# Encoder layer with 32 experts on eight cores: sixteen experts cast to bf16 ahead of time instead of twelve, and no barrier before the expert stage

## The edit

The diff changes five things. `PRE` names 16 experts instead of 12, and `CAST_A` places 36 quarter casts in the projections instead of 27: one each in tiles 4 to 7, 28 in tiles 8 to 23 (the halves in `n + 0.5` are a second cast within the tile), and 4 in tiles 24 to 31. `CAST_B` has one more, and six are issued in `pool_C` behind the load of expert 2. The first barrier goes: M begins on each engine as C ends, and loads of late casts wait for a semaphore. The token weights are worked out behind `place`, and one product of the table goes from VectorE to GpSimd. In `act_C` the copies of tile 14 go ahead of the norm of tile 15.

```diff
-    PRE = (0, 1, 2, 3, 7, 10, 13, 16, 19, 22, 25, 28)
-    CAST_A = tuple(range(5, 32))
+    PRE = (0, 1, 2, 3, 5, 8, 10, 12, 15, 17, 19, 21, 24, 26, 28, 30)
+    CAST_A = tuple(sorted([4, 5, 6, 7] + list(range(8, 24)) + [n + 0.5 for n in range(8, 24) if n % 4 != 3] + [25, 27, 29, 31]))
     CAST_G = (2, 5, 8, 11, 13)
-    CAST_B = tuple(range(1, 48, 3))
+    CAST_B = tuple(range(1, 48, 3)) + (47,)
...
+        c_cast, CAST0 = c_win, 48
...
+        NCC = 4 * len(PRE)
+        LATE = next(x for x in PRE if 4 * PRE.index(x) + 4 > NCA)
+        assert LATE > NBUF
...
+                    for m in range(NCA):
+                        if CAST_A[m] == n + 0.5:
+                            cast(e, m, c_pre)
...
-                    cast(e, NCA + CAST_G.index(k), c_pre)
+                    cast(e, NCA + CAST_G.index(k), c_cast)
...
-                    cast(e, NCG + CAST_B.index(n // 2), c_pre)
+                    cast(e, NCG + CAST_B.index(n // 2), c_cast)
...
-                e.wait_ge(d_op, s + 4)
+                e.wait_ge(d_op, s + 3)
+                if s == 0:
+                    e.wait_ge(pl_ov, 2 * NX + 5)
...
+            def turned(j):
+                if j > 1:
+                    e.wait_ge(p_rt, j - 1)
+                for half in range(2):
+                    e.wait_ge(p_tu, 2 * j + half + 1)
+                    e.activation(out=u2Tf[j % 2][:, half * 4:half * 4 + 4, :].rearrange("p c t -> p (c t)"), in_=pf[4 + half][:, :], func=AF.Copy).then_inc(a_u2T, 1)
...
+                if n == NTO - 1:
+                    turned(n - 1)
...
+                if 0 < n < NTO - 1 or n == NTO:
+                    turned(n - 1)
...
+            def token_weights(n):
...
-                e.tensor_tensor(out=rhs_t[:, :, 0, :], in0=r_eq, in1=across(trib[:, 574:606], NCL), op=ALU.mult).then_inc(d_op, 1)
...
+            token_weights(62)
...
-            e.wait_ge(c_pre, 16 * NCB)
-            e.wait_ge(p_U, NIT)
-            load_expert(e, 0)
             for tb in range(4):
                 normalized(e, tb, True, pl_mk)
+                if tb == 0:
+                    e.wait_ge(c_pre, 16 * NCA)
+                    e.wait_ge(p_U, NIT)
+                    load_expert(e, 0)
...
-            load_expert(e, 2)
-            e.memset(wovr[1], 0.0).then_inc(pl_ov, 1)
             e.wait_ge(pl_u2, NTO)
             for b in range(NU):
                 e.wait_ge(st_u2[b], 16 * len(range(b, NTO, NU)))
+            load_expert(e, 2)
+            for m in range(NCB, NCC):
+                cast(e, m, c_cast)
+            e.memset(wovr[1], 0.0).then_inc(pl_ov, 1)
             e.wait_ge(d_lg, NTO)
             e.wait_ge(a_rs, 3 * NTO)
             e.memset(wovr[0], 0.0).then_inc(pl_ov, 1)
+            e.wait_ge(d_op, 1)
+            e.tensor_tensor(out=rhs_t[:, :, 0, :], in0=r_eq, in1=trib[:, 574:606].unsqueeze(2).broadcast_to([128, 2 * NTO, NCL]), op=ALU.mult).then_inc(pl_ov, 1)
...
-            e.wait_ge(pl_ov, 2 * NX + 4)
+            e.wait_ge(pl_ov, 2 * NX + 5)
...
+                    if ex + NBUF == LATE:
+                        e.wait_ge(c_cast, CAST0 + 16 * (NCC - NCA))
...
             pe_C(e)
+            pe_M(e)
             gate(e, "pe", 1)
-            pe_M(e)
-            gate(e, "pe", 2)
...
```

More of the change, by code:

```diff
@@ L1546, in route @@
                 e.tensor_reduce(out=r_gs, in_=r_ex4, axis=AX.X, op=ALU.add).then_inc(d_rt, 1)
-                e.wait_ge(d_rt, 28)
+                e.tensor_tensor(out=r_mb, in0=r_oa, in1=down(rvec[:, 92:124], NTO), op=ALU.mult).then_inc(d_rt, 1)
+                e.tensor_tensor(out=r_mb2, in0=r_ob, in1=down(rvec[:, 92:124], NTO), op=ALU.mult).then_inc(d_rt, 1)
+                e.wait_ge(d_rt, 30)
+                e.tensor_reduce(out=r_e[:, 0:NTO], in_=r_mb, axis=AX.X, op=ALU.add).then_inc(d_rt, 1)
+                e.tensor_reduce(out=r_e[:, NTO:], in_=r_mb2, axis=AX.X, op=ALU.add).then_inc(d_rt, 1)
+                e.wait_ge(d_rt, 32)
+            def token_weights(n):
                 e.reciprocal(out=r_gw, in_=r_gs).then_inc(d_rt, 1)
@@ L1551, in route @@
                 e.tensor_scalar(out=r_w1, in0=r_e2, scalar1=1.0, scalar2=None, op0=ALU.add).then_inc(d_rt, 1)
-                e.wait_ge(d_rt, 30)
+                e.wait_ge(d_rt, n + 2)
                 e.reciprocal(out=r_w2, in_=r_w1).then_inc(d_rt, 1)
-                e.wait_ge(d_rt, 31)
+                e.wait_ge(d_rt, n + 3)
                 e.tensor_tensor(out=r_w1, in0=r_w2, in1=r_gw, op=ALU.mult).then_inc(d_rt, 1)
-                e.wait_ge(d_rt, 32)
+                e.wait_ge(d_rt, n + 4)
                 e.tensor_tensor(out=r_w2, in0=r_gw, in1=r_w1, op=ALU.subtract).then_inc(d_rt, 1)
[L1558 to L1563, removed]
+                e.wait_ge(d_rt, n + 5)
                 e.tensor_copy(out=wtok[:, 0, :], in_=r_w1)
@@ L1567, in place @@
             def place():
-                n = 37
+                n = 32
                 e.memset(r_cum[0], 0.0).then_inc(d_rt, 1)
@@ L2081, in scalar_program @@
             act_C(e)
+            act_M(e)
             gate(e, "act", 1)
-            act_M(e)
-            gate(e, "act", 2)
             act_F(e)
@@ L2092, in vector_program @@
             dve_C(e)
+            dve_M(e)
             gate(e, "dve", 1)
-            dve_M(e)
-            gate(e, "dve", 2)
             dve_F(e)
@@ L2103, in gpsimd_program @@
             pool_C(e)
+            pool_M(e, e.to_reg(NEXP * 128 - 1), e.to_reg(2 * OWN - 1), e.to_reg(4 * OWN - 1), e.to_reg(OWN - 1))
             gate(e, "pool", 1)
-            pool_M(e, e.to_reg(NEXP * 128 - 1), e.to_reg(2 * OWN - 1), e.to_reg(4 * OWN - 1), e.to_reg(OWN - 1))
-            gate(e, "pool", 2)
         def sync_program(e):
@@ L2113, in sync_program @@
             sp_C(e)
+            sp_M(e)
             gate(e, "sp", 1)
-            sp_M(e)
-            gate(e, "sp", 2)
             sp_F(e)
```

## The computation

```python
u = _rmsnorm(h, norm1_w[l]); proj = u @ w_in[l]            # projections
h = h + mixed @ w_out[l]
u = _rmsnorm(h, norm2_w[l])
# top group of 4, then top 2 of its 8 experts; 32 experts of 1024 x 512
yb = (silu(xblk @ w_gate[eid]) * (xblk @ w_up[eid])) @ w_down[eid]
h = h + weighted sum of each token's two expert rows
return _rmsnorm(h, final_norm_w)
```

## The kernel as it stood

| | before |
|---|---|
| time, median of 3 runs | 1528.37 us (1524.8 to 1551.81) |
| profiled execution, its own time | 1530.17 us |
| its span, slowest core | 1528.6 us (cores 1489.1 to 1528.6) |
| TensorE busy | 1137.4 us, 74% |
| VectorE, ScalarE, GpSimd busy | 52%, 40%, 39% |
| chain of waits | TensorE 41%, DMA 33%, issue 9%, VectorE 8% |
| DMA queue 1 | 109.89 MB, 22.9% |

### Profiler output for the unedited kernel

One profiled execution on the slowest core, in us unless ns is written; L12 is line 12 of the kernel. 1 busy time (PEld: TensorE's weight loads), 2 busy tenths in 40 slices (PEclk: granted clock), 3 DMA queues, 4 the chain that ended last, 5 costly groups with the idle time before them and its releaser, 6 DMA issues.

```text
span 1528.6 us, 31216 instructions; the slowest of 8 cores (1489.1 to 1528.6 us)
## 1 busy us (share of the span) xinstructions
PE 1137.4 (74%) x10083; PEld 747.2 (49%) x10204; DVE 794.8 (52%) x1492; ACT 608.9 (40%) x1393; POOL 596.8 (39%) x642
## 2 busy tenths in 40 slices
PE   2979999997757777748991797977977987988300
PEld 1545655554434555525671565655655655665200
DVE  1446777774455678865438433433333432442278
ACT  2656667774546797663430121111111211111033
POOL 1225565662322257744244354333334333432100
PEclk9999999999955699869985898998999999999755
DMA  9777677679778668786751399999999999998898
GB/s 188 168 160 151 137 151 150 144 155 148 136 161 187 175 97 155 153 159 214 248 205 44 113 170 222 194 227 232 187 229 228 185 225 223 206 209 181 293 303 333
DMA packets 89160, 284.45 MB, mean 186 GB/s; under 512 B 24064, under 2 KB 58112, under 8 KB 80684
## 3 DMA queue, kind: packets, MB, share of 16 engines
q0 software_dynamic: 31712, 172.57, 58.4%
q1 hardware_dynamic: 57292, 109.89, 22.9%
HBM read 539.76 MB, written 114.82 MB: 428 GB/s over the span
## 4 chain that ended last, share of the span: by engine, by line
PE 41%; DMA 33%; issue 9%; DVE 8%; POOL 4%; ACT 4%; DVEq 0%; POOLq 0%; SPq 0%; ACTq 0%
DMA YT<-arena 19%; PE p_pf L462 11%; DMA KS<-arena 4%; PE p_pf L1855 3%; PE p_pf L1867 3%; DMA out<-arena 3%; PE p_pf L493 2%; PE p_pb L1263 2%; DMA arena<-w_in 2%; PE p_pb L1420 2%; PE p_pf L1878 2%; PE p_pf L1409 2%; PE p_pf L518 1%; PE p_pf L1411 1%; DVE arena L1324 1%
## 5 line engine op out<-in xcount | busy, mean ns | idle before, releaser
L462 PE MATMUL p_pf<-arena 128*128 128x512 bf16 x976 | 232.5, 386 | 13.2 <-DMA arena<-w_in 7.4
L1855 PE MATMUL p_pf<-arena 128*128 128x192 bf16 x2048 | 192.4, 255 | 58.5 <-DVE arena L1983 58.5
L1855 PEld LDWEIGHTS p_pf<-arena 128*128 128x128 bf16 x2048 | 182.2, 101 | 70.5 <-issue 61.9
L1942 ACT ACTIVATE arena<-p_pf 128x192 f32<-128x192 f32 x128 | 42.3, 331 | 282.6 <-PE p_pf L1855 210.7
L462 PEld LDWEIGHTS p_pf<-arena 128*128 128x128 bf16 x1024 | 97.0, 99 | 116.6 <-issue 15.1
L1762 POOL DMA_INDIRECT arena<-ew,arena x30 | 31.1, 1036 | 248.8 <-PE p_pf L1905 240.5
L1324 POOL TENSOR_TENSOR arena<-arena 128x512 bf16<-128x512 bf16 x74 | 90.1, 1219 | 80.2 <-ACT arena L1311 79.4
L1311 ACT ACTIVATE arena<-p_pf,arena 128x1024 bf16<-128x1024 f32 x96 | 105.2, 1113 | 31.5 <-PE p_pf L1230 31.0
L2010 DVE COPY arena<-p_pf 128x512 f32<-128x512 f32 x60 | 39.7, 689 | 140.5 <-DMA YT<-arena 129.2
L1867 PE MATMUL p_pf<-arena 128*128 128x512 bf16 x450 | 109.1, 397 | 3.1 <-issue 2.0
L1263 PE MATMUL p_pb<-arena 128*64 128x128 bf16 (+1 forms) x1280 | 69.4, 252 | 37.9 <-DVE arena L1324 22.3
(11 more groups left out here) (264 smaller groups left out, 2407.1 us busy)
## 6 DMA issues: line engine op xcount, KB each, us to landing
arena<-ew POOLq DMA_DIRECT2D x20, 3072.0 KB, 36.1
WS<-ew POOLq DMA_DIRECT2D x48, 768.0 KB, 9.6
arena<-WS POOLq DMA_DIRECT2D x12, 3072.0 KB, 30.9
arena<-xw SPq DMA_DIRECT2D x48, 512.0 KB, 4.3
arena<-YT SPq DMA_DIRECT2D x16, 1024.0 KB, 11.0
H<-arena SPq DMA_DIRECT2D x16, 512.0 KB, 5.1
arena<-H SPq DMA_DIRECT2D x16, 512.0 KB, 16.1
out<-arena SPq DMA_DIRECT2D x16, 512.0 KB, 9.7
```

What stands on the lines that cost most here:

```text
L462: ins = e.matmul(t[:, 0:c1 - c0], lhsT=xnT[i % 2][:, c, :], rhs=wtile[c0][:, c, :], start=(c == 0), stop=(c == 7))
L1855: ins = e.matmul(pf[u % 3][:, t * 256:t * 256 + CAP], lhsT=w[:, c, fc * 128:(fc + 1) * 128], rhs=xT[ex % 2][:, c, :], start=(c == 0), stop ...
L1942: e.activation(out=sgb[q % 2][:, 0:CAP], in_=pf[u % 3][:, 0:CAP], func=AF.Silu).then_inc(a_sl, 1)
```

## Forecast, written ahead of the run

The prediction took the DMA engines to bound the experts' stage, with TensorE near behind. Its sum was 1528 - 40 - 6 + 12 - 8 = 1486 us, 8 times in 10 between 1464 and 1513 us.

## On the chip

Run time went up by 1.2%.

| | before | changed |
|---|---|---|
| time, median | 1528.47 us (1524.80 to 1551.81) | 1571.17 us (1539.94 to 1625.12) |
| ratio to before, 95% interval | | 1.0123 (1.0063 to 1.0184) |
| projections end (TensorE's last there) | 413.7 us | 455.9 us |
| linear attention | 95.4 us | 97.5 us |
| dilated attention | 149.9 us | 150.7 us |

The stages are medians over the eight cores of the profiled executions, cut at TensorE's last (or first) instruction of each.

A forecast was written before the change was run, and what follows sets the result against it.

The forecast's parts named there:

- Experts, -40 us: Expert stage, saturated by DMA: four more experts read as bf16 from WS take 4 x 10 = 40 us out.
- Projections, +12 - 8 us: Projections: added casts bring tiles 8 to 23 to DMA share 0.96, 12 us allowed; tiles 24 to 31 give back 8.
- The prediction's own way to the other side: Projections saturate, tiles 8 to 23 take 16 us instead of 13.7, expert stage gains only 20 us: about 1539 us.
- The relief at the end, -8 us: Projections, tiles 24 to 31: four casts fewer, 20 us of DMA time, may give back 8 us.
- Routing, -6 us: Routing loses VectorE's 2.14 us product, small token-weight operations and the barrier, together about 6 us; six casts beside it cost little.

## Review

### Why the prediction was wrong

The forecast was 1486 us, 3% faster; the kernel became 1.2% slower (ratio 1.0123, 1.0063 to 1.0184). The main cause: the second casts in tiles 8 to 23 of the projections, 12 further transfers that each copy a quarter of an expert's weights from float32 to bf16. With those 12 casts left out (three experts then compute with another expert's copy, at the same load sizes) the projections end at 407.1 us instead of 455.9, and the kernel takes 0.9754 of the time before (0.9592 to 0.9916). With all 36 casts of the projections kept, but spread over tiles 4 to 31, it takes 1.0003 of the time before (0.9929 to 1.0076).

**Experts, -40 us: right.** It was said that four more experts read as bf16 free 10 us of DMA time each in a stage that is full of DMA. The stage went from 573.9 to 535.7 us, 38.2 us less, still at a DMA share of 1.01 on core 4, with TensorE busy for 89 of 100 us.

**Projections, +12 - 8 us: this step failed.** It was said that tiles 8 to 23 come to a DMA share of about 0.96, "it fits, but barely", with 12 us for late transfers. That stretch became 48.6 us longer (220.1 to 268.7). Two terms of the sum for it were too small.

- A cast was priced at 5 us of all engines, by the bytes that it reads and the mean of queue 0. In tiles 8 to 23 it measured 6.0 us before and 6.2 us after (medians over the cores). It also writes its bf16 copy to memory, which the price left out; that this is the reason no run shows.
- The share of 0.68 was that of core 0 from 200 to 300 us. Over the whole stretch and all cores it was 0.73 (96.9 and 62.8 us of DMA time in 220.1 us), and single cores had 0.65 to 0.78. Eleven more casts of 6.0 us are 66 us, 0.30 of the stretch: 1.03 instead of 0.96 (an estimate). It does not fit. With 21 casts there, where the same count gives 0.86 and 0.88 was measured, the stretch took 219.8 us, as long as before (the median; three of the eight cores took 228 to 244 us).

An overrun of 3% is 7 us, though, not 48.6. In memory traffic (an estimate, 2.36 MB a cast and 1.2 MB a tile) the stretch moves 83 MB; the fullest 100 us of the changed kernel moved 340 GB/s, at which 83 MB take 244 us, half of the loss. In the rest of the time the transfers ran below that rate: the DMA engines stood idle for 34 us of the stretch (median over the cores), by the schedule while a late tile holds back the next casts. Why it comes out the same each time, 269 to 271 us in four kernels with 26 or 27 casts in the stretch, stays open. The prediction's own way to the other side, a projection stage that saturates with tiles of 16 us, is what came (16.8 us in the mean); what went with it there, an expert stage that gives back only 20 us, did not.

The Trainium skill, "HBM Reference", section "Specifications (TRN2)", gives about 358 GB/s as a core's share; the 340 GB/s of the fullest 100 us lies just below it. No run here names what sets the limit. That the engines themselves can be faster is seen: with the rows of the casts cut in two, which left mostly 4 or 6 packets running at a time instead of 15 or 16, a cast cost 3.8 us of all engines for the same bytes (in packets of 12 KB instead of 24.6).

**How the loss shows.** A key store took 25.5 us to land, for its packets take turns with the casts'. That decides which tile waits; what the runs show of it is that taking this wait away did not shorten the stretch. With a third buffer for every stored tile the stores held nothing, the loads of x took 40 to 43 us instead, and the stretch was 269.6 us. With casts in 3 KB packets the stores landed in at most 18.7 us, and it was 270.1 us (there each cast cost 6.8 us of all engines and with a third buffer 6.7, instead of 6.2, so neither run alone would prove as much). Moving casts without adding any cost time as well: the kernel before with its 27 casts pressed into tiles 8 to 23 took 1.0238 of its time (1.0074 to 1.0401). What is not separated is how much of the 48.6 us is pure volume and how much is engine time lost while a tile stalls: over the stretch the DMA share was 0.87 in the changed kernel, 0.92 with three buffers and 0.96 with the 3 KB packets, at the same length.

**The relief at the end, -8 us: right in kind.** Tiles 24 to 31, with four casts placed there instead of eight, took 64.0 us instead of 75.4, 11.4 less. About 4 us of the projections' 42.2 were lost before tile 8 already (its start moved from 119.6 to 123.6 us), where one cast more is issued; this was not in the sum.

**Routing, -6 us: wrong in sign.** The product that left VectorE and the barrier were to give 6 us. Routing on TensorE went from 31.8 to 35.1 us, and the way from there to the first expert from 11.9 to 11.5 us: the barrier had cost nothing to speak of. GpSimd got the product and, behind the six casts, its two clears of 10.4 us now fall into the routing, where VectorE waits for it. VectorE's two instructions on core 4 of the changed kernel (start, us, engine line op, out<-in):

```profile
868.53 4.91 DVE L1595 COPY arena<-arena 128x32 f32<-128x32 f32 x1
...
886.30 4.07 DVE L1634 TENSOR_SCALAR arena<-arena 128x1984 bf16<-128x1984 bf16 x1
```

and the same two on core 4 of the kernel before:

```profile
816.53 0.18 DVE L1579 COPY arena<-arena 128x32 f32<-128x32 f32 x1
...
829.57 0.74 DVE L1618 TENSOR_SCALAR arena<-arena 128x1984 bf16<-128x1984 bf16 x1
```

GpSimd at that time in the changed kernel, core 4:

```profile
863.02 10.38 POOL L1734 MEMSET arena<- 128x12288 bf16 x1
886.34 3.49 POOL L1736 TENSOR_TENSOR arena<-arena 128x1984 bf16<-128x1984 bf16 x1 [12.94 <-DVE arena L1632]
```

The copy ends at 873.44 us with the clear (873.40), and the other ends 0.54 us behind the product. That is 4.7 and 3.3 us more on that core, read from the traces (no run moved the clears or the product), against the 2.14 us of the product and the small token-weight operations that left VectorE's chain. The Trainium skill, "SBUF — State Buffer", section "SBUF: two separate sides", has GpSimd and certain VectorE instructions share a pair of ports, which the first to start holds for its whole instruction while the other blocks. The trace agrees for these two: both last until GpSimd's instruction is over.

**Not foreseen, +7.7 us.** The 17th cast in the dilated attention is issued just ahead of the load of the output weights, on the same queue. On core 4 before (start, us, what), and then after:

```profile
665.68 15.70 DMA arena<-w_out
```

```profile
711.22 23.75 DMA arena<-w_out
```

TensorE waits for those weights: 8 us, read from the traces; no run moved the cast. The stage from there to the last product went from 140.7 to 148.4 us (148.2 us in the kernel without the second casts, which has that cast too; 142.2 us in the kernel before with its casts moved, which has not).

### What to carry to other kernels

Before work is moved into a stage because "its DMA share is 0.7", take that share over the whole stretch and all cores (0.73 here, not 0.68) and price the work at what one of its kind costs in that stretch (6.0 us, not 5): the sum was 1.03 and not 0.96. Then move by the stretch and not by the sum: here five more casts in tiles 8 to 23 were free on five of the eight cores, and eleven cost 49 us, more than the 38 us that the four more bf16 experts gave back. Look also at what stands next in the same queue (a cast ahead of the one load that is waited for cost 8 us), and give GpSimd nothing beside a chain on VectorE without pricing what it holds up.

### What the runs showed of the hardware

- The same cast packet of 24,576 bytes took 2.2 to 3.2 us (medians of the eight cores, tiles 8 to 23) in one kernel, that without the second casts, and 3.2 to 3.3 us on all cores of the changed kernel. One core's DMA share can mislead: at the same work it was 0.59 on one core and 0.77 on another.
- Splitting the rows of the casts in two, with the same bytes, left at most 9 packets of queue 0 in flight at a time and made the kernel 1.186 times as long as the one before; it was bound by these transfers at a DMA share of only 0.53 (200 to 300 us on core 4), and a cast then cost 3.8 us of all engines instead of 6.2.
- A copy of 32 columns on VectorE took 4.91 us instead of 0.18 beside a clear on GpSimd, while reductions and products of 512 columns on VectorE during the same clear took 0.69 us as always:

```profile
866.95 0.69 DVE L1591 TENSOR_TENSOR arena<-arena 128x512 f32<-128x512 f32 x1 [0.46 <-DVE arena L1589]
867.75 0.69 DVE L1593 TENSOR_REDUCE arena<-arena 128x32 f32<-128x512 f32 x1
```
